# A two-block layer stack on one core: the first block's latent-attention projections moved to steps 7 to 31, its rotary sum moved into the score contraction, and the first output projection moved to steps 40 to 50

## The diff under test

The latent heads' projections leave steps 37 and 40 to 45. Queries go to steps 7, 10, 13 and 15, keys to 23, 24, 29 and 31, values to 25 and 26; they get buffers of their own that are free at that time. The weights of these projections are loaded earlier accordingly. The rotation is no longer summed on VectorE: the products with cosine and sine stay in separate rows, the rotated part of a key is written twice (64 rows in place of 32), and the score matmul contracts over 128 rows in place of 96. Three VectorE operations per head (two products and a sum, on 32 rows) become one product on 64 rows. GpSimd's two copies of the rotated key move from after step 39 to before the weights of the third value group. The eight pieces of the output projection's first part move from steps 46 to 52 and 54 to steps 40, 41, 43, 44, 46, 47, 49 and 50, so that steps 37, 42, 45, 48, 51, 52 and 54 have no fill. The splitting of the output weights follows in ScalarE's and GpSimd's order.

```diff
@@ TensorE, weights and steps
+            if n == 2:
+                add(("uq", l), "w_uq", ...)
+            if n == 3:
+                add(("ukv", l), "w_ukv", ...)
...
-OUT0_STEPS = (46, 47, 48, 49, 50, 51, 52, 54)
+UQ_STEPS = {7: (0, 7), 10: (1, 7), 13: (2, 6), 15: (3, 7)}
+MK_STEPS = {23: (0, 7), 24: (1, 6), 29: (2, 6), 31: (3, 6)}
+MV_STEPS = {25: (0, 7), 26: (1, 7)}
+OUT0_STEPS = (40, 41, 43, 44, 46, 47, 49, 50)
...
-        mq, mv = cut(QKA, 4, T), cut(VB, NT, 256)
-        mk01, mk23 = cut(QKA + 2048, 2, T), cut(CB + 1024, 2, T)
+        mq, mk23 = cut(CUM, 4, T), cut(CB + 1024, 2, T)
+        mv = grid(place("mv", NT * 256, F32, nsq_off)[0], 256)
+        mk01 = grid(place("mk01", 2 * T, F32, nacc_off)[0], T)
...
-                            a, bs = mq[0:96, h, qs], [mk[h][0:96, 0:ke]]
+                            a, bs = mq[:, h, qs], [mk[h][:, 0:ke]]
@@ ScalarE
-                          28: ("q", l, 5), 31: ("wo", l, 0, 0), 35: ("wo", l, 0, 1), 37: ("wo", l, 0, 2),
-                          48: ("wo", l, 0, 3), 50: ("wo", l, 1, 0), 52: ("wo", l, 1, 1), 55: ("wo", l, 2, 0),
+                          28: ("q", l, 5), 33: ("wo", l, 0, 0), 35: ("wo", l, 0, 1), 37: ("wo", l, 0, 2),
+                          42: ("wo", l, 0, 3), 45: ("wo", l, 1, 0), 48: ("wo", l, 1, 1), 51: ("wo", l, 2, 0),
@@ VectorE
-                    if 40 <= s < 44:
-                        r = s - 40
-                        b = 7 - r % 2
-                        dve.wait_ge(pe_done, at("pe", "mq", l, r))
-                        dve.wait_ge(pe_done, at("pe", "s", l, 39))
-                        dve.wait_ge(pool_done, at("pool", "krs", l))
-                        V.tensor_tensor(krt[64:96, r % 2, :], ps[96:128, b, :], sinr, ALU.mult).then_inc(
-                            dve_done, tick("dve"))
-                        V.tensor_tensor(mq[64:96, r, :], ps[64:96, b, :], cosr, ALU.mult).then_inc(
-                            dve_done, tick("dve"))
-                        dve.wait_ge(dve_done, now("dve"))
+                    if s in UQ_STEPS:
+                        r, b = UQ_STEPS[s]
                         dve.wait_ge(act_done, at("act", "mq", l, r))
-                        V.tensor_tensor(mq[64:96, r, :], mq[64:96, r, :], krt[64:96, r % 2, :], ALU.add).then_inc(
+                        V.tensor_tensor(mq[64:128, r, :], ps[64:128, b, :], turns, ALU.mult).then_inc(
                             dve_done, tick("dve", ("mq", l, r)))
@@ GpSimd
+                pool.wait_ge(dve_done, at("dve", "h", ("ckv", l), 0))
+                pool.wait_ge(pool_done, now("pool"))
+                G.tensor_copy(mk01[64:128], krb[64:128, :].unsqueeze(1).to_broadcast([64, 2, T])).then_inc(
+                    pool_done, tick("pool"))
+                pool.wait_ge(dve_done, at("dve", "sm", l, 15))
+                G.tensor_copy(mk23[64:128], krb[64:128, :].unsqueeze(1).to_broadcast([64, 2, T])).then_inc(
+                    pool_done, tick("pool", ("mk0", l)))
                 split(("v", l, 2))
...
-                split(("wo", l, 0, 3))
-                split(("wo", l, 1, 0))
+                split(("wo", l, 1, 1))
                 scale_diff(7)
-                split(("wo", l, 1, 1))
                 split(("wo", l, 2, 0))
```

More of the change, by code:

```diff
@@ L77, in weight_jobs @@
                 add(("v", l, (n + 1) // 2), "w_in", l, 0, KT, [((FV, DV, DV + 256)[(n + 1) // 2], 256)])
-        add(("uq", l), "w_uq", l, 0, 2, [c for h in range(4)
-                                         for c in ((96 * h, 96), (96 * h + 80, 16), (96 * h + 64, 16))])
-        add(("ukv", l), "w_ukv", l, 0, 1, [(128 * h, 64) for h in range(4)] + [(128 * h + 64, 64) for h in range(4)])
+            if n == 2:
+                add(("uq", l), "w_uq", l, 0, 2, [c for h in range(4)
+                                                 for c in ((96 * h, 96), (96 * h + 80, 16), (96 * h + 64, 16))])
+            if n == 3:
+                add(("ukv", l), "w_ukv", l, 0, 1,
+                    [(128 * h, 64) for h in range(4)] + [(128 * h + 64, 64) for h in range(4)])
         for j in range(4):
@@ L158 @@
 QKA, QKB, VA, VB, CN, KRB, KRT = 4096, 7168, 10240, 11264, 12288, 13824, 14336
-CB, CUM, BF, SBF, PTB, OBA, LAMT = 15360, 17408, 17920, 19456, 21504, 23040, 25088
+CB, CUM, BF, SBF, PTB, OBA, LAMT, DUMP = 15360, 17408, 17920, 19456, 21504, 23040, 25088, 25216
 GUH, GUL, YB = 0, 11264, 22528
@@ L703, in fill1 @@
                             tile_part(x, 2 * (s // 16) + (1 if s % 16 < 9 else 2), 6 if x == "k" else 7, c, m)
-                    if s == 37:
-                        pe.wait_ge(dve_done, at("dve", "h", ("ckv", l), 0))
-                        (n, _, w), = plain(("ukv", l))
[L707 to L710, removed]
+                    if s in UQ_STEPS:
+                        r, b = UQ_STEPS[s]
+                        if r == 0:
+                            for m in range(2):
+                                pe.wait_ge(dve_done, at("dve", "h", ("cq", l), m))
+                        (n, _, w), = plain(("uq", l))
+                        claim([b], "dve", "mq", l, r)
+                        chain(ps[:, b, :], [(w[:, k, 128 * r:128 * r + 128], cn[:, k, :]) for k in range(2)],
+                              ("mq", l, r), *([("used", n)] if r == 3 else []))
+                    elif s in MK_STEPS:
+                        h, b = MK_STEPS[s]
+                        if h == 0:
+                            pe.wait_ge(dve_done, at("dve", "h", ("ckv", l), 0))
+                        (n, _, w), = plain(("ukv", l))
+                        claim([b], "act", "mk", l, h)
+                        chain(ps[0:64, b, :], [(w[:, 0, 64 * h:64 * h + 64], cn[:, 2, :])], ("mk", l, h),
+                              *([("used", n)] if h == 3 else []))
+                    elif s in MV_STEPS:
+                        x, b = MV_STEPS[s]
+                        (n, _, w), = plain(("ukv", l))
+                        claim([b], "act", "mv", l, x)
+                        for t in (2 * x, 2 * x + 1):
+                            chain(ps[:, b, 256 * (t % 2):256 * (t % 2) + 256],
                                   [(cn[:, 2, 128 * t:128 * t + 128], w[:, 0, 256:512])], ("mv", l, t))
@@ L714, in fill1 @@
                             turn_out(2 * (s - 38) + x, 6 + x, 0, 1, 2, 3)
-                    elif 40 <= s < 44:
-                        r = s - 40
[L717 to L729, removed]
                     elif s in OUT0_STEPS:
@@ L1383, in follow1 @@
                                 high_tile(x, 2 * (s // 16) + (1 if s % 16 < 9 else 2), 6 if x == "k" else 7)
[L1384 to L1390, removed]
+                    if s in UQ_STEPS:
+                        r, b = UQ_STEPS[s]
+                        act.wait_ge(pe_done, at("pe", "mq", l, r))
+                        nc.scalar.activation(mq[0:64, r, :], ps[0:64, b, :], ACT.Copy).then_inc(
+                            act_done, tick("act", ("mq", l, r)))
+                    if s in MK_STEPS:
+                        h, b = MK_STEPS[s]
+                        act.wait_ge(pe_done, at("pe", "mk", l, h))
+                        nc.scalar.activation(mk[h][0:64, :], ps[0:64, b, :], ACT.Copy).then_inc(
+                            act_done, tick("act", ("mk", l, h)))
+                    if s in MV_STEPS:
+                        x, b = MV_STEPS[s]
+                        act.wait_ge(pe_done, at("pe", "mv", l, 2 * x + 1))
+                        nc.scalar.activation(mv[:, 2 * x:2 * x + 2, :],
+                                             ps[:, b, :].rearrange("p (t c) -> p t c", t=2), ACT.Copy).then_inc(
+                            act_done, tick("act", ("mv", l, x)))
                     if s in (38, 39):
@@ L1417, in follow1 @@
                             act.wait_ge(act_done, now("act"))
-                            nc.scalar.activation(norm_sq[:, 0, 0:128],
+                            nc.scalar.activation(cut(DUMP, 128),
                                                  ob_sets[1 + h // 2][:, 2 * x + y, 128 * (h % 2):128 * (h % 2) + 128],
@@ L1976, in _ @@
                                 ALU.add).then_inc(dve_done, tick("dve", ("fx", l)))
-                cosr, sinr = cut(COS, T)[64:96], cut(SIN, T)[96:128]
+                turns = cut(COS, T)[64:128]
+                cosr, sinr = turns[0:32], turns[32:64]
                 dve.wait_ge(tab1_loaded, 16 * (l + 1))
                 V.tensor_tensor(krb[64:96, :], ps[64:96, 3, :], cosr, ALU.mult).then_inc(dve_done, tick("dve"))
-                V.tensor_tensor(krt[64:96, 0, :], ps[96:128, 3, :], sinr, ALU.mult).then_inc(
+                V.tensor_tensor(krt[64:96, 0, :], ps[96:128, 3, :], sinr, ALU.mult).then_inc(dve_done, tick("dve"))
+                V.tensor_tensor(krb[96:128, :], ps[96:128, 3, :], sinr, ALU.mult).then_inc(dve_done, tick("dve"))
+                V.tensor_tensor(krt[96:128, 0, :], ps[64:96, 3, :], cosr, ALU.mult).then_inc(
                     dve_done, tick("dve", ("kr", l)))
@@ L2595, in _ @@
```

(12 more changed lines are left out.)

## What the kernel has to compute

```python
h = rmsnorm(x, ln1_g[i]) @ w_in[i]
(fq, fk, fv, ff, dq, dk, dv, c_q, c_kv, k_r) = jnp.split(h, split_points, axis=-1)
o_fox = fox_group(fq, fk, fv, ff, fgate_b[i])                  # 4 heads of 64, gated causal
o_diff = diff_group(dq, dk, dv, ...)                           # 4 heads, two maps each, v of 128
o_mla = mla_group(c_q, c_kv, k_r, q_norm_g[i], w_uq[i], kv_norm_g[i], w_ukv[i], pos)
x = x + jnp.concatenate([o_fox, o_diff, o_mla], axis=-1) @ w_o[i]

def mla_group(c_q, c_kv, k_rope_raw, ...):                     # the latent heads
    q = to_heads(rmsnorm(c_q, q_norm_g) @ w_uq, MLA_HEADS)     # 64 plain + 32 rotated per head
    q = jnp.concatenate([q[..., :64], rope(q[..., 64:], pos)], axis=-1)
    kv = to_heads(rmsnorm(c_kv, kv_norm_g) @ w_ukv, MLA_HEADS)
    k_nope, v = kv[..., :64], kv[..., 64:]
    k_r = rope(k_rope_raw[:, None], pos)                       # one rotated key for all heads
    k = jnp.concatenate([k_nope, broadcast(k_r)], axis=-1)
    ...                                                        # softmax(q k^T / sqrt(96)) v
def rope(x, pos):
    return concat([x1 * cos - x2 * sin, x1 * sin + x2 * cos])
```

## Where the time went without the edit

| | before |
|---|---|
| median of 3 runs (range) | 2583.51 us (2581.18 to 2583.63) |
| the profiled execution | 2579.49 us, span 2577.5 us |
| TensorE matmuls busy | 2497.7 us (97%) |
| VectorE, ScalarE, GpSimd busy | 1206.1 (47%), 987.7 (38%), 978.6 us (38%) |
| chain of work that ended last | PE 78%, DVE 15%, ACT 3%, issue 2%, POOL 2% |
| mean granted TensorE clock | 0.988 |

### One profiled run, no edit

How to read it: one execution, slowest core, us unless ns; L and a number is a source line. 1 busy time by engine, 2 the same in 40 slices (tenths; PEclk the granted TensorE clock), 3 DMA queues, 4 the chain that set the end, 5 groups by cost and what they waited for, 6 DMA issues and landing times.

```text
span 2577.5 us, 32394 instructions
## 1 busy us (share of the span) xinstructions
PE 2497.7 (97%) x12482; PEld 2023.1 (78%) x12482; DVE 1206.1 (47%) x2190; ACT 987.7 (38%) x1731; POOL 978.6 (38%) x512
## 2 busy tenths in 40 slices
PE   9998999999999899999999999999999999899998
PEld 6886788888788678888888777878787787887776
DVE  4356589530235647974025421521241242546664
ACT  5455344432255535444333223121222222455552
POOL 3322355765432225576653223222222223322231
PEclk9999999999999999999999999999999999999999
DMA  4211244222321123532331111111111111110100
GB/s 175 72 46 66 90 169 183 98 92 96 114 66 62 50 82 139 196 115 94 107 117 57 50 34 64 42 41 66 50 57 34 49 58 42 53 66 25 32 27 33
DMA packets 54584, 200.48 MB, mean 78 GB/s; under 512 B 6176, under 2 KB 6176, under 8 KB 53664
## 3 DMA queue, kind: packets, MB, share of 16 engines
q1 hardware_dynamic: 52272, 189.27, 21.3%
q10 hardware_dynamic: 2160, 9.15, 1.0%
HBM read 196.29 MB, written 2.10 MB: 77 GB/s over the span
## 4 chain that ended last, share of the span: by engine, by line
PE 78%; DVE 15%; ACT 3%; issue 2%; POOL 2%; DVEq 0%; ACTq 0%; POOLq 0%
PE ps L868 25%; PE ps L540 18%; PE ps L560 16%; PE ps L590 11%; DVE arena L1936 7%; DVE arena L2129 1%; PE ps L759 1%; DVE arena L2126 1%; DVE norm_sq L1900 1%; PE ps L1182 1%; POOL norm_acc L2582 1%; POOL wl L2569 1%; PE ps L775 1%; DVE hl L1912 1%; PE ps L986 1%
## 5 line engine op out<-in xcount | busy, mean ns | idle before, releaser
L2569 POOL TENSOR_TENSOR wl<-wring,wh 128x1024 fp32r<-128x1024 f32 (+1 forms) x305 | 770.9, 2528 | 1257.9 <-ACT wh L1222 1246.5
L1222 ACT ACTIVATE wh<-wring 128x1024 fp32r<-128x1024 f32 (+1 forms) x305 | 317.1, 1043 | 556.4 <-PE ps L868 318.6
L540 PE MATMUL ps<-hh,wh 128*128 128x512 f32 x768 | 300.0, 391 | 9.8 <-DVE hl L1912 5.1
L540 PE MATMUL ps<-hh,wl 128*128 128x512 f32 x768 | 299.1, 389 | 0.0
L540 PE MATMUL ps<-hl,wh 128*128 128x512 f32 x768 | 299.0, 389 | 0.0
L590 PE MATMUL ps<-arena 128*128 128x512 f32 (+2 forms) x912 | 266.8, 429 | 15.5 <-ACT arena L1449 5.5
L590 PEld LDWEIGHTS ps<-arena 128*128 128x128 f32 x912 | 143.0, 193 | 100.7 <-issue 77.5
L560 PE MATMUL ps<-hh,wh 128*128 128x512 f32 (+1 forms) x472 | 202.3, 429 | 4.9 <-DVE hl L2550 2.4
L560 PE MATMUL ps<-hh,wl 128*128 128x512 f32 (+1 forms) x472 | 189.4, 401 | 0.0
L560 PE MATMUL ps<-hl,wh 128*128 128x512 f32 (+1 forms) x472 | 189.0, 400 | 0.0
L1936 DVE CUSTOM_DVE_ANT_0 arena<-arena 128x1024 f32<-128x1024 f32 x96 | 182.6, 1902 | 8.6 <-DVE arena L2129 0.3
(11 more groups left out here) (334 smaller groups left out, 5242.0 us busy)
## 6 DMA issues: line engine op xcount, KB each, us to landing
wring<-wts SPq DMA_DIRECT2D x290, 512.0 KB, 3.3
arena<-wts SPq DMA_DIRECT2D x48, 512.0 KB, 4.1
wring<-wts SPq DMA_DIRECT2D x16, 384.0 KB, 2.9
xL<-xt SPq DMA_DIRECT2D x4, 512.0 KB, 5.3
arena<-tab SPq DMA_DIRECT2D x1, 2048.0 KB, 15.6
arena<-cv ACTq DMA_DIRECT2D x2, 1024.0 KB, 5.0
arena<-tab ACTq DMA_DIRECT2D x1, 2048.0 KB, 7.9
out_t<-xL ACTq DMA_DIRECT2D x8, 256.0 KB, 2.1
```

The source lines that it names most:

```text
L540: mm = nc.tensor.matmul(o[0], a, b, start=start and k == first and j == 0, stop=stop and k == last and j == 2)
L1222: nc.scalar.activation(wh[:, sn % SPLIT_SLOTS, :kn * w], raw(u)[:, :kn * w], ACT.Copy).then_inc(act_done, tick("act", ("hi", u)))
L2569: G.tensor_tensor(wl[:, sn % SPLIT_SLOTS, :kn * w], raw(u)[:, :kn * w], wh[:, sn % SPLIT_SLOTS, :kn * w].bitcast(F32), ALU.subtract).then_inc(
```

## On the chip

Run time went up by 0.85%.

| | before | after |
|---|---|---|
| median (range), 4 runs each | 2582.35 us (2574.44 to 2583.63) | 2601.98 us (2599.15 to 2603.57) |
| span of the profiled execution | 2577.5 us | 2601.8 us |
| TensorE idle, first layer, steps 0 to 62 | 12.8 us | 16.5 us |
| TensorE idle, second layer, steps 0 to 62 | 12.5 us | 15.7 us |
| VectorE busy | 1206.1 us | 1194.6 us |

The changed kernel is slower: ratio 1.0085, 95% interval 1.0067 to 1.0104. VectorE has 11.5 us less to do, as the diff says; nothing of that shows in the time.

A forecast was written before the change was run, and what follows sets the result against it. TensorE was taken to bound the first block's attention nearly everywhere. Late steps 10.9 us less and early steps 8.9 more make net 2 us less per layer, 4 in two: 2579.5 us, between 2565 and 2590.

The forecast's parts named there:

- TensorE's work stays as it is: First block's attention: the change leaves TensorE's matmul work as it is; only its idle time and clock can change.
- the late steps give back 10.9 us: Steps 37 to 54 of a layer: from 61.0 us to about 50 us, 10.9 less.
- the early ones take 8.9 more: Steps 7 to 31 of a layer: 12.5 us taken on, less filled waits and clock gain, plus bank waits: 8.9 us more.
- contracting over 128 rows in place of 96 streams the same columns: Attention matmuls of the first block: the longer contraction adds no TensorE work.
- The size of the moved work: Values, queries and keys moved out of steps 37 to 54 into steps 7 to 31: 14.0 us, about 12.5 with overlap.
- the moved work fills 2 us of the early waits: Steps 7 to 31: moved projections fill about 2 us of the waits at steps 16 and 32.
- 0.3 us of new waits for PSUM banks: Steps 7 to 31: the moved projections add new waits for PSUM banks costing 0.3 us.
- it keeps the clock up, worth 1.9 us: Steps 7 to 31: the moved work may keep TensorE's clock up, worth 1.9 us per layer.
- Steps 40 to 50 were to stay full: Steps 40 to 50: TensorE stays full, with output pieces of 2.83 us.
- the emptied steps 51 to 54 to idle 4 us: Steps 51 to 54: losing the pieces that hid the last normalization and transposes gives an estimated 4 us of new idle.
- The strongest way to the other side: Clock drops as before, empty steps 51 to 54 wait 7 us: about 3 us lost per layer, 2589.5 us; no own chance.

## Afterwards

### Why the prediction was wrong

It was forecast that TensorE's work stays as it is, that the late steps give back 10.9 us per layer while the early ones take 8.9 more, and that the time falls by 4 us. It rose by 19.6 us, from 2582.35 to 2601.98.

**The main cause was not in the sum at all.** The prediction read the diff at the attention steps and left out the two VectorE products that the new form of the rotated key adds ahead of step 0. They take 1.4 us, and delay a 1.21 us scan until GpSimd's split of a weight tile has begun; the scan then shows 3.27 us, because it runs only once the split is over. TensorE idles 1.45 us for it and then runs at a mean clock of 0.55 for 11.26 us. The lead-in, the stretch from the gate's bias to step 0, grew from 27.89 and 29.37 us in the two layers to 34.19 and 34.18. With the two products moved behind the scan the changed kernel took 2591.91 us; with the products left there, and GpSimd's split told to wait for the scan, 2591.67 us; and the kernel before, with these two products alone added, went from 2580.74 to 2589.26 us. So 8 to 10 of the 20 us come from an overlap of two operations on engines that the prediction's sum left out. Part of that is idle time, 1.45 us per layer, and part the clock, which fell at the same place without idle time in other executions, but for a shorter stretch: the lead-in took 32.5 to 34.2 us in the four profiled layers with the held scan, and 27.9 to 31.0 us in the eight without it.

The Trainium skill, in "SBUF — State Buffer", section "SBUF: two separate sides", says that VectorE and GpSimd share one pair of SBUF ports as an exclusive lock: an operation of VectorE with two SBUF inputs and one of GpSimd that reads SBUF do not share it, and the one that starts second waits for the other's whole instruction. The trace agrees: the scan ended 1.07 us after the split did, and in the kernel before, where the scan came first, it was the split that was long (3.09 us against 2.34 us alone). The profile shows such a held operation as a long one, not as a wait.

**That contracting over 128 rows in place of 96 streams the same columns: right.** A pair of score matmuls of 256 columns took 0.60 us with 96 rows before and 0.60 us with 128 after:

```profile
251.63 0.60 PE L759 MATMUL ps<-arena 96*128 96x256 f32 x2
```

```profile
261.01 0.60 PE L767 MATMUL ps<-mk,arena 128*128 128x256 f32 x2
```

The size of the moved work, put at 12.5 us per layer, was a little short: TensorE's busy time in steps 0 to 32 rose by 12.1 us in the first layer (105.67 to 117.77) and 14.8 in the second, and with the estimated cost of the low clock taken off (length times missing share of the clock) by 13.8 and 13.5. What is added here is taken from the late steps, so this does not move the time by itself.

**That the moved work fills 2 us of the early waits, for 0.3 us of new waits for PSUM banks: wrong.** Idle time in those steps of the first layer was 4.52 us before and 4.50 after. The query at step 15 was put behind the very event that TensorE waited for. It goes to PSUM bank 7, which VectorE's low parts of an earlier query tile must leave first: it waited 1.75 us for them, and the scores of step 16, which had waited 1.33 us for the same low parts, now did not. The key at step 31 shortens the wait of step 32's scores from 1.82 to 0.83 us, but takes bank 6, so that the next key tile waited 1.40 us for ScalarE's copy out of it. The wait of step 16's scores before the change:

```profile
126.12 0.33 PE L759 MATMUL ps<-kh,qs 128*128 128x128 f32 x1 [1.33 <-DVE qs L1995]
```

That it keeps the clock up, worth 1.9 us, held in one layer and not in the other: over steps 0 to 32 the mean clock rose from 0.969 to 0.986 in the first, worth 1.7 us, and fell from 0.984 to 0.976 in the second, which cost 1.2. The early steps took 12.1 and 14.8 us more, not 8.9.

**That the late steps give back 10.9 us: it was 8.3 and 7.8.** (So over steps 37 to 56 in the two layers; over steps 37 to 54 of the first, as in the prediction, it was 9.4.) Two terms failed. Steps 40 to 50 were to stay full and the emptied steps 51 to 54 to idle 4 us; in steps 46 to 56 TensorE idled 5.35 us after the change and 0.59 before. Of that, 1.86 us come after the emptied step 48, for a copy of VectorE (L2100). For the next 1.93 us, ScalarE's row shows why. At the emptied step 51 it has the last normalization of a two-map head (L1423 to L1430) and a weight split (L1230) to do, in order, ahead of the next exponential and the copy (L1454) that TensorE waits for:

```profile
261.67 0.31 ACT L1423 ACTIVATE arena<-arena 128x128 f32<-128x128 f32 x1 [0.25 <-DVE arena L2109]
...
262.98 1.04 ACT L1230 ACTIVATE wh<-wring 128x1024 fp32r<-128x1024 f32 x1
263.92 0.49 ACT L1445 ACTIVATE arena<-arena,st 128x256 f32<-128x256 f32 x1
264.32 0.19 ACT L1445 ACTIVATION_READ_ACCUMULATOR arena<-arena,st 128x1 f32 x1
264.41 0.25 ACT L1454 ACTIVATE arena<-ps 128x128 f32<-128x128 f32 x1
```

The normalization and the split together take 2.3 us. Before the change the normalization stood in this step too, beside an output piece of about 2.8 us, and the splits in steps 48, 50, 52 and 55, each beside a piece; the change puts four splits into emptied steps (42, 45, 48 and 51). With no piece in steps 51 and 52 TensorE came to step 53 early and waited 1.93 us there, and 1.50 us more two steps on. With the two products behind the scan, putting the output pieces and their splits back at steps 46 to 54 took the time from 2591.91 to 2586.18 us. The other term is the clock, which the sum kept at full speed here: over steps 37 to 56 it fell from 1.000 to 0.971 in the first layer and from 0.975 to 0.916 in the second, by the estimate 1.7 and 3.4 us more.

**The strongest way to the other side** was named in kind for the steps: the clock still falls and the emptied steps wait. It was priced at 3 us per layer; the steps cost 3.8 and 7.4 us. It had no chance of its own; a slower kernel as a whole was given 0.17.

What remains is 5.4 us, with the products behind the scan and the pieces back. Of the 7.3 us between the spans of that kernel's profile and of the one before, 3.9 lie in the steps and 3.1 in the lead-in of the first layer (30.95 us at a mean clock of 0.89, against 27.89 at 1.00), and by the traces this is low clock. Steps 0 to 62 took 209.46 and 209.23 us at 0.976, against 207.52 and 207.30 at 0.984 before; at full clock that would be about 204.4 and 204.2 against 204.2 and 204.0 (for the changed kernel, about 207.9 and 206.1). So by this estimate the moved projections alone cost next to nothing at full clock. Why the clock is low more often with them stays open; in steps 40 to 45 of that kernel, where TensorE has only attention matmuls left (6.89 us busy of 11.39 in the first layer), its mean was 0.80 and 0.78 in the two layers, against 1.00 and 0.92 before.

### What to carry to other kernels

When a diff adds small operations to an engine that "is not the bottleneck", follow each one to the next result that the bottleneck waits for, and look at what the other engines do at that moment: here 1.4 us of VectorE work cost 8 to 10 us. A fill closes a wait only if it depends on nothing that the wait depends on, and if the bank that it takes is free again when the next piece wants it. And a piece of long matmul work hides not only itself but the serial work of the other engines in its step; before moving it, list what those engines do there. Low clock is a term of its own: compare the granted clock of each stretch before and after, here about 13.6 of 22.3 us.

### What the runs showed of the hardware

An overlap of VectorE's scan (two SBUF inputs, 4 by 512) with a GpSimd subtraction of 128 by 1024 makes the one that starts second longer by about what is left of the first: the scan went from 1.21 us to 3.27 with 2.20 us of the split left, the split from 2.34 to 3.09 with 0.93 us of the scan left. TensorE's clock fell to its lower level behind four matmuls of 4 contraction rows in the kernel with the products behind the scan (0.55 and 0.60 from 54 to 62 us), although TensorE had not idled ahead of them, while in the first layer of the kernel before it stayed at 1.00 over the same matmuls. In the second layer of the kernel before it fell there too, without idle time (0.50 from 720 to 722 us). With 1.45 us of idle time ahead of them, in the changed kernel, the low stretch lasted longer, to 64.8 us.
